# Two gate projections of the next tile moved behind the output projection and the cross-attention

## The diff under test

The gate fills of channels 0 and 1 (`m < 2`, four fills) of tiles 1 to 7 are issued during the tile before: the pair m = 0 right behind the output projection, the pair m = 1 ahead of the last turn behind the cross-attention. Their weights (columns 0 to 255 of both gate halves, 1 MB) form a group `g0` of their own in the ring; the old groups are still loaded whole. Their values wait in two new 4 KB buffers. The branch fills of the gate stage are spread over the steps that are left. The scratch for software DMA is set to 8 KB.

```diff
+def gate_ahead(t, m):
+    return t > 0 and m < 2
 def group_of(key):
+    if k in ("ga", "gs") and gate_ahead(key[1], key[2]):
+        return ("g0", key[1])
...
 def dense_line(t):
+    def gates(t, m):
+        e = L.fill(8 * mm, "ga", t, m)
+        L.put(e + 0.2, "gx", t, m, 0)
+        e = L.fill(8 * mm, "gs", t, m)
+        L.put(e + 0.2, "gx", t, m, 1)
+        L.put(e + 0.9, "gl", t, m)
+        L.put(e + 1.8, "ge", t, m)
+    behind = {m: [m - 1] for m in range(1, 9)}
+    if t:
+        behind.update({1: [], 2: [0], 3: [1, 2]} if t < NT - 1 else {1: [], 2: [], 3: [0, 1, 2]})
     for m in range(9):
+        if m < 8 and not gate_ahead(t, m):
+            gates(t, m)
+        for b in behind.get(m, ()):
+            L.fill(4 * mm, "ba", t, b)
+            e = L.fill(4 * mm, "bs", t, b)
+            L.put(e + 0.4, "gm", t, b)
...
     hr, pr, tr_, xr = {}, {}, {}, {}
+    if t + 1 < NT:
+        gates(t + 1, 0)
     for s in range(7):
...
     for tb in range(4):
+        if tb == 3 and t + 1 < NT:
+            gates(t + 1, 1)
         e = L.fill(8 * 0.06, "tr", "x", t, tb, after=xr[tb])
...
+    ahead2 = [sb("ahead%d" % i, [128, 2, TT], F32)[:] for i in range(2)]
...
+        if k == "g0":
+            return [(rows_of("w_in", 0, 8, c_, c_ + 256), n_, 2048 * i, 8, 256) for i, (c_, n_) in enumerate(((2048, "w_in_4"), (3072, "w_in_6")))]
...
+    def gate_buffer(t, m):
+        return ahead2[m] if gate_ahead(t, m) else e2[m % 2]
...
-        nc = bass.Bass("TRN2", target_bir_lowering=False)
+        nc = bass.Bass("TRN2", target_bir_lowering=False, dynamic_dma_scratch_size=8 * KB)
```

More of the change, by code:

```diff
@@ L206, in dense_line @@
     mm = 0.216
-    for m in range(9):
[L209 to L219, removed]
+    def gates(t, m):
[8 more added lines that the diff above has]
+        behind.update({1: [], 2: [0], 3: [1, 2]} if t < NT - 1 else {1: [], 2: [], 3: [0, 1, 2]})
+    for m in range(9):
+        if m < 8 and not gate_ahead(t, m):
[4 more added lines that the diff above has]
+            L.put(e + 0.4, "gm", t, b)
     ready = L.at + 1.8
@@ L619, in time_of @@
         return {"am": 1.32, "begin": 1.1, "pl": 0.7, "pn": 0.7}.get(k, 1.0)
-    return 1.1 if k == "ldw" and u[1] in ("up", "br") else SP_US.get(k, 0.45)
+    return 1.1 if k == "ldw" and u[1] in ("up", "br", "g0") else SP_US.get(k, 0.45)
 def kilobytes(u):
@@ L643, in pacing @@
         tile = None if k == "ssm" else u[3 if u[1] == "tr" else 2]
+        if u[1] in ("ga", "gs") and gate_ahead(u[2], u[3]):
+            tile -= 1
         w.append((us, k, tile))
@@ L1082, in behind_attention, with gate_buffer_free @@
         return [("dve_oa", NT - 1, 3)] if key[0] in ("out", "xs", "xo", "tr", "xt", "up", "dn") and key[1 if key[0] != "tr" else 2] == NT - 1 else []
+    def gate_buffer(t, m):
+        return ahead2[m] if gate_ahead(t, m) else e2[m % 2]
+    def gate_buffer_free(t, m):
+        if gate_ahead(t, m):
+            return ("dve_gate", "bs", t - 1, m) if t > 1 else None
+        g = 8 * t + m - 2 if t == 0 or m > 3 else 8 * t + m - 4
+        return ("dve_gate", "bs", g // 8, g % 8) if g >= 0 else None
     def bank(*key):
@@ L1106, in second_half @@
             if k in ("ga", "gs"):
-                wv = wview(g)
+                wv = wview(g, 1 if g[0] == "g0" and k == "gs" else 0)
                 for kc in range(4, 8):
@@ L1623, in act_program @@
                 key = ("ga", "gs")[i]
-                g = 8 * t + m - 2
-                for w in need("act", ("pe_f", key, t, m), ("dve_gate", "bs", g // 8, g % 8) if g >= 0 else None, ("dve_c", "nbgate")):
+                for w in need("act", ("pe_f", key, t, m), gate_buffer_free(t, m), ("dve_c", "nbgate")):
                     act.wait_ge(*w)
-                act.activation(out=e2[m % 2][:, i, :], in_=bank(key, t, m), func=AF.Exp, scale=-1.0, bias=nbgate[:, 8 * i + m:8 * i + m + 1]).then_inc(*up("act_gate", "gx", t, m, i))
+                act.activation(out=gate_buffer(t, m)[:, i, :], in_=bank(key, t, m), func=AF.Exp, scale=-1.0, bias=nbgate[:, 8 * i + m:8 * i + m + 1]).then_inc(*up("act_gate", "gx", t, m, i))
             elif k == "gl":
@@ L1631, in act_program @@
                     act.wait_ge(*w)
-                act.activation(out=e2[m % 2], in_=e2[m % 2], func=AF.Ln, bias=1.0).then_inc(*up("act_gate", "gl", t, m))
+                act.activation(out=gate_buffer(t, m), in_=gate_buffer(t, m), func=AF.Ln, bias=1.0).then_inc(*up("act_gate", "gl", t, m))
             elif k == "ge":
@@ L1636, in act_program @@
                     act.wait_ge(*w)
-                act.activation(out=e2[m % 2], in_=e2[m % 2], func=AF.Exp, scale=-1.0).then_inc(*up("act_gate", "ge", t, m))
+                act.activation(out=gate_buffer(t, m), in_=gate_buffer(t, m), func=AF.Exp, scale=-1.0).then_inc(*up("act_gate", "ge", t, m))
             elif k == "pn":
@@ L2015, in dve_program @@
                     dve.wait_ge(*w)
-                dve.tensor_tensor(out=m1, in0=e2[m % 2][:, 0, :], in1=bank("ba", t, m), op=ALU.mult).then_inc(*up("dve_gate", "ba", t, m))
+                dve.tensor_tensor(out=m1, in0=gate_buffer(t, m)[:, 0, :], in1=bank("ba", t, m), op=ALU.mult).then_inc(*up("dve_gate", "ba", t, m))
                 for w in need("dve", ("pe_f", "bs", t, m)):
                     dve.wait_ge(*w)
-                dve.scalar_tensor_tensor(out=m2, in0=e2[m % 2][:, 1, :], scalar=0.5, in1=bank("bs", t, m), op0=ALU.mult, op1=ALU.mult).then_inc(*up("dve_gate", "bs", t, m))
+                dve.scalar_tensor_tensor(out=m2, in0=gate_buffer(t, m)[:, 1, :], scalar=0.5, in1=bank("bs", t, m), op0=ALU.mult, op1=ALU.mult).then_inc(*up("dve_gate", "bs", t, m))
                 own("dve_gate", "bs", t, m)
```

## The program it belongs to

```python
h = rms_norm(x, norm_mix_pre)
q, k, v, u, gate_logits = split(h @ w_in)            # gate_logits: 2048 wide
gate_attn, gate_ssm = split(sigmoid(gate_logits + b_gate))
o_attn = stick_breaking_attention(q, k, v)
o_ssm = s5_branch(u, ...)
merged = gate_attn * (o_attn @ w_branch_attn) + gate_ssm * (o_ssm @ w_branch_ssm)
x = x + rms_norm(merged @ w_out)
x = x + rms_norm(memory_cross_attention(rms_norm(x), ...))
f = conv_ffn(rms_norm(x), ...)                       # up (1024 -> 5632), conv, gelu, down
x = x + rms_norm(f)
```

## Where the time went without the edit

| | before |
|---|---|
| median of 3 runs | 3252.01 us (3245.74 to 3271.83) |
| the profiled execution | 3244.98 us, span 3243.4 us |
| TensorE busy | 2960.8 us (91%) |
| ScalarE busy | 2502.3 us (77%) |
| VectorE busy | 2120.9 us (65%) |
| GpSimd busy | 439.5 us (14%) |
| chain that ended last | PE 69%, ACT 11%, issue 8%, DVE 5%, DMA 5% |

### Profiler output for the unedited kernel

How to read it: one execution, slowest core, us unless ns; L and a number is a source line. 1 busy time by engine, 2 the same in 40 slices (tenths; PEclk the granted TensorE clock), 3 DMA queues, 4 the chain that set the end, 5 groups by cost and what they waited for, 6 DMA issues and landing times.

```text
span 3243.4 us, 55512 instructions; the slowest of 8 cores (3232.5 to 3243.4 us)
## 1 busy us (share of the span) xinstructions
PE 2960.8 (91%) x16971; PEld 1338.5 (41%) x16971; DVE 2120.9 (65%) x3841; ACT 2502.3 (77%) x3161; POOL 439.5 (14%) x612
## 2 busy tenths in 40 slices
PE   5998877699999899989999899999999999899989
PEld 2554455334343433434344334333434334333444
DVE  3771299467845785478647774679457855786576
ACT  5565478788878887888898788888898889888552
POOL 1002000011210012011101120112100210111112
PEclk8999899899999999999999999999999999999999
DMA  9769987595854343533354425333443425233643
GB/s 253 170 183 148 182 126 132 130 192 118 172 160 155 90 121 115 188 103 103 97 175 119 117 75 192 118 92 122 156 130 101 130 95 188 77 93 98 190 117 111
DMA packets 463255, 440.47 MB, mean 136 GB/s; under 512 B 54600, under 2 KB 433624, under 8 KB 459864
## 3 DMA queue, kind: packets, MB, share of 16 engines
q1 hardware_dynamic: 411920, 402.17, 41.8%
q0 software_dynamic: 50880, 34.71, 9.3%
q10 hardware_dynamic: 168, 0.04, 0.0%
HBM read 416.95 MB, written 80.74 MB: 153 GB/s over the span
## 4 chain that ended last, share of the span: by engine, by line
PE 69%; ACT 11%; issue 8%; DVE 5%; DMA 5%; POOL 1%; SPq 1%; ACTq 0%; DVEq 0%; POOLq 0%
PE pp L1409 7%; PE pp L1310 6%; PE pp L1412 6%; PE pp L1119 6%; PE pp L1319 5%; PE pp L1394 5%; PE pp L1123 4%; PE pp L1362 4%; PE pp L1128 4%; PE pp L1257 3%; PE pp L1109 3%; PE pp L1265 3%; PE pp L1163 2%; ACT att_mem L1567 2%; ACT att_mem L1575 2%
## 5 line engine op out<-in xcount | busy, mean ns | idle before, releaser
L1575 ACT ACTIVATE att_mem<-pp 128x1024 bf16<-128x1024 f32 (+2 forms) x576 | 548.4, 952 | 198.8 <-PE pp L1412 193.2
L1560 ACT ACTIVATE att_mem<-pp 128x1024 bf16<-128x1024 f32 (+2 forms) x576 | 548.5, 952 | 179.2 <-PE pp L1398 64.6
L1567 ACT ACTIVATE att_mem<-att_mem 128x1024 bf16<-128x1024 bf16 (+2 forms) x576 | 565.7, 982 | 0.4
L1933 DVE TENSOR_TENSOR att_mem<-att_mem 128x1024 bf16<-128x1024 bf16 (+3 forms) x512 | 336.2, 657 | 320.5 <-ACT att_mem L1567 316.7
L1409 PE MATMUL pp<-att_mem,ntri 128*128 128x512 bf16 (+3 forms) x1152 | 332.1, 371 | 48.4 <-ACT att_mem L1567 47.5
L1310 PE MATMUL pp<-work 128*128 128x512 bf16 x1300 | 334.1, 379 | 13.3 <-DVE work L2102 11.7
L1119 PE MATMUL pp<-work 128*128 128x512 bf16 x1300 | 334.9, 380 | 0.0
L2187 POOL TENSOR_TENSOR work<-work 128x512 bf16<-128x512 f32 x176 | 226.4, 1317 | 795.5 <-ACT work L1681 631.6
L1412 PE MATMUL pp<-att_mem,nones 128*128 128x512 bf16 (+2 forms) x1088 | 310.2, 367 | 0.0
L1394 PE MATMUL pp<-att_mem 64*128 64x512 bf16 (+3 forms) x1152 | 217.3, 372 | 67.3 <-ACT att_mem L1575 65.0
L2096 DVE SCALAR_TENSOR_TENSOR work<-pp,cols,work 128x511 f32<-128x511 f32 x352 | 260.4, 740 | 14.5 <-ACT work L1675 13.9
(11 more groups left out here) (272 smaller groups left out, 4931.4 us busy)
## 6 DMA issues: line engine op xcount, KB each, us to landing
work<-up_bf SPq DMA_DIRECT2D x176, 512.0 KB, 5.4
work<-x SPq DMA_DIRECT2D x64, 512.0 KB, 6.2
work<-w_in_bf SPq DMA_DIRECT2D x32, 1024.0 KB, 9.4
work<-down_bf SPq DMA_DIRECT2D x32, 1024.0 KB, 5.2
work<-w_out_bf SPq DMA_DIRECT2D x16, 1024.0 KB, 5.9
work<-xq_bf SPq DMA_DIRECT2D x16, 1024.0 KB, 6.9
work<-xo_bf SPq DMA_DIRECT2D x16, 1024.0 KB, 6.7
out<-work SPq DMA_DIRECT2D x32, 512.0 KB, 3.6
```

Source lines behind the costliest of these rows:

```text
L1560: act.activation(out=ew_sb[n % 4][:, :, c0:TT], in_=pz[:, :, c0:TT], func=AF.Exp).then_inc(*up("act_e", n))
L1567: act.activation(out=sp_sb[n % 2][:, :, c0:TT], in_=ew_sb[n % 4][:, :, c0:TT], func=AF.Ln, bias=1.0).then_inc(*up("act_sp", n))
L1575: act.activation(out=ew_sb[n % 4][:, :, c0:TT], in_=pz[:, :, c0:TT], func=AF.Exp).then_inc(*up("act_w", n))
L1933: dve.tensor_tensor(out=rn[:, :, c1:TT], in0=ro[:, :, c1:TT], in1=s_[:, :, c1:TT], op=ALU.add).then_inc(*up("dve_R", n))
```

## Measured

Slower: a run takes 1.6% more time than it did.

The changed kernel took 3305.42 us against 3252.92 us for the kernel before, run beside it. The ratio is 1.0162 (95% interval 1.0137 to 1.0188): slower by about 52 us, where 3225 us was forecast. Some executions of either kernel are disturbed, one die running at a lower clock; they are left out of every ratio here.

A forecast was written before the change was run, and what follows sets the result against it. It took TensorE to bound the repeating tiles. Holes (3.5 us) plus clock (1.5) less attention's wait (1) gave 4 us a tile, 28 us for seven tiles: 3225 us, range 3198 to 3252.

The forecast's parts named there:

- strongest way to the other side: First up-projection weights wait for the new group's ring slot: 5.5 us lost in every tile, about 3263 us.
- the slower side: The whole kernel slower by over 1%: chance 0.06.
- a gain of 28 us: Over seven tiles, 4 us a tile from holes and clock, less the wait of attention.
- the moved amount: Four gate fills, about 7 us, leave the full gate stage for holes behind the output projection in each tile.
- 3.5 from the holes: Behind the output projection, holes in TensorE's work take about 3.5 of the 7 us moved in each tile.
- 1.5 from the clock: Behind the output projection, the clock held up gives back about 1.5 us a tile, of about 5 us lost.
- 1 for attention: Attention now waits behind the gates' exponentials on ScalarE, costing 1 us a tile.
- The two holes that the prediction named: TensorE idle 2.66 us at the first cross-attention fill, and 1.78 us and more like it at the last turn.

The follow-up runs named there:

- the runs meant to separate that: Early gate fills count nothing when attention is dealt out, on the slot-rule kernel and on the one with tile 1's gates also left in place: 3259.45 and 3260.33 us.

## Review

### Why the prediction was wrong

**The main cause: weights that come late.** The change makes the next tile's early gate weights hold one of five ring slots until the second early gate pair is done, and the first up-projection weights are assigned to that very slot. They are issued when that pair ends, just at the last turn, and take 4.7 us to land. On the slowest core the up-projection then started 5.2 to 9.2 us behind the last turn in each of seven tiles, before the change 0.4 to 0.9 us; that is 41 us. With nothing changed but the rule that picks the slot, so that these weights take a slot that is free 37 us earlier, the kernel took 3259.8 us (1.0028 times the kernel before, against 1.0162), and the start was at 0.4 to 1.3 us again: about 43 us of the 52.

**The prediction named this and left it out.** As its strongest way to the other side it said that little time is left before the up-projection weights are used, and priced it at 39 us, from 5.5 us in every tile. The mechanism was right, and so was the size (42 us in tiles 0 to 6 on the median core). The failing step was the weighing: the sum put these weights at nothing, and the slower side had a chance of 0.06. The rows would have settled it. The issue cannot come before the gate pair ends, the gate pair was placed directly ahead of the last turn, the turn is followed by the up-projection within 0.45 us, and a load takes 5.4 us by its median. No room was left in any tile, so it was a certain cost.

**With that cost in the sum the forecast would still have been too low.** The prediction's own time for that case was 3263 us, since it kept a gain of 28 us; 3305 were measured. On the median core the changed kernel is 54 us longer: 42 us for the late weights and about 12 for the wait of the next paragraph, less about 5 us of gain. The first part, which the change does not touch, came out 4.4 us longer; it varied by 8 us between the runs, and why is open.

**A wait that the prediction did not see.** The first early gate fill needs the next tile's normalised input, whose load is issued only when the gate stage ends. In tile 0 it took 29.3 us to land, and TensorE ran nothing else until it had: 4.0 to 18.6 us, depending on the core. Behind it the first gate matmuls ran at the slower of two clock levels: four took 1.86 us instead of 1.03. With tile 1's gates left in their own stage tile 0 was back at 349.8 us, from 371.6 (349.5 before the change); 6.2 of these 22 us are tile 0's late weights and about 3.5 are gate fills counted to another tile, so about 12 are the wait and the clock behind it. In the other tiles of the changed kernel the load takes 7.3 to 10.6 us and lands in time. Why it is slow in tile 0 is argued, not shown by a run: GpSimd issues conversions of up-projection weights at 697.59 and 713.04 us, around the load's issue at 699.46, and from 697 to 729 us the DMA engines are busy for 0.97 of the time while they move 174 GB/s; in tile 4, with no such conversion under way, they are busy for 0.87 and move 313 GB/s. The Trainium skill says, in "DMA: Bandwidth & Descriptors", section "Issuing engines are not separate DMA queues", that transfers started by the scalar, sync or gpsimd engine run on the same 16 DMA engines and interleave; the trace agrees, as in those 32 us SyncE's transfers took 57.5% of the 16 engines' time and GpSimd's 39.2%.

**The gain from the holes: the moved amount right, the filling not.** Four gate fills, about 7 us, did leave each gate stage: from the up-projection of tile 6 to that of tile 7, where four fills go and none come back, the kernel with the late weights removed took 283.2 us against 291.8. The 10 us of idle time and the lower clock behind the output projection were there too. But the sum won 4 us a tile: 3.5 from the holes and 1.5 from the clock, less 1 for attention. With the late weights removed, the six tiles from the up-projection of tile 0 to that of tile 6 took 2044.5 us against 2049.1 before, about 0.8 us each. Over the stretch from the output projection to the up-projection, taken over tiles 1 to 6 and all cores, TensorE's idle time went from 10.3 to 9.7 us while about 7 us of work were put in, and the mean clock rose from 0.946 to 0.962, which over some 80 us is worth an estimated 1.3 us. So the term of 3.5 us of holes a tile was the wrong one; it measured 0.6. The two holes that the prediction named stayed: 2.66 us at the first cross-attention fill became 2.26, as the first pair runs ahead of the turn and the hole opens behind it; 1.78 us in attention ahead of the last turn became 1.69, as the second pair starts behind it. The rest of the holes are short waits of attention for ScalarE at many places, and a fill standing at one place does not reach the others. Whether attention steps that came with the fills also took part is open: the runs meant to separate that had the same order of work as those without the edit.

**What the clock did.** The levels in these rows are two: a pair of 512-column matmuls of attention takes 0.59 us in the full stages and 1.01 to 1.06 us behind the idle stretch ahead of the up-projection, where the mean granted clock is 0.82. The Trainium skill, "TensorE: Matmul & The Clock Gate", section "Part 1: The HAM clock gate", names an idle state at 1.2 GHz and a busy one at 2.4 GHz; the rows agree. The forecast that the early fills would hold the clock up was not met in the changed kernel (0.93 over the stretch of tile 4 before and after), because the change made a new idle stretch itself.

**What is left.** With the slot rule alone 0.3% remains over the kernel before (1.0028, and 1.0048 when the same program ran on another chip); the wait in tile 0 is larger than that. Removing it too did not help: with both edits the kernel took 3260.0 us, as tile 7's attention output then came late and its first branch fill waited 6.4 to 7.7 us, and tile 6 was 15 us longer in all. The smaller scratch for software DMA, set on the kernel before alone, cost nothing (0.9977).

### What to carry to other kernels

When work is moved ahead in a kernel that prefetches through a ring, follow its weights: a group that lives longer keeps its slot from whatever the ring gives that slot next, and if that next group is needed right behind the moved work, its load time is paid in full each time. Choosing the slot that is used up first costs one line and gave about 43 us here. And when a rival cost can be settled by adding up rows already at hand, settle it and put it into the sum, rather than give it a small chance. Idle time in a stretch is worth only as much as the moved work can reach: ask at which instruction each hole stands, whether what is moved stands there too, and whether its input is ready by then.

### What the runs showed that was not expected

The profile's list of waits put only 6.4 us on the late weights, of the 41 us that they cost on that core. The program orders each engine's work in a small model of the engines, which counts when a load lands. So the order had been laid out with the lateness known: attention steps stood ahead of the up-projection, and part of the time showed as their waits for ScalarE. These were 95.1 us in sum in the changed kernel, 86.6 before and 78.5 with the slot rule alone, on the same core. The rest of the gap is work of those steps, some of it at the lower clock, and stands in no list of waits. The distance from the last turn to the next stage showed it; the waits list did not.

One and the same 1 MB load took 25.1 us in tile 0 of the kernel before without any harm, and 29.3 us after, when it was waited for. A slow transfer with slack is invisible until something is moved in front of it.
